# The differential heads' normed output tiles, made on GpSimd instead of VectorE

**Trace summary.** The page is one execution under the profiler, slowest core; times in us unless marked ns, Lnnn a source line. Parts: engine busy times, 40 slices in busy tenths (PEclk is TensorE's granted clock), DMA queues, the critical chain, the costliest instruction groups (busy, mean ns, idle before and its releaser), DMA issues.

```text
span 2921.8 us, 65781 instructions; the slowest of 8 cores (2899.4 to 2921.8 us)
## 1 busy us (share of the span) xinstructions
PE 2755.0 (94%) x23920; PEld 1643.7 (56%) x23920; DVE 1345.3 (46%) x3282; ACT 1248.4 (43%) x1705; POOL 592.3 (20%) x1074
## 2 busy tenths in 40 slices
PE   5899998999999999999978999999999999999998
PEld 3445567874444458448443555777744444674573
DVE  4755446774335221222776553566633442112237
ACT  4255588992223110220452655899922231102114
POOL 4510012222102110111356000222211021001113
PEclk9999999999999999999989999999999999999999
DMA  8334542215435674676563425322154466756762
GB/s 186 80 78 79 82 56 46 48 34 66 39 59 129 87 96 64 87 105 91 161 153 88 94 63 79 57 46 47 34 63 39 87 121 82 92 68 91 107 86 116
DMA packets 350700, 239.79 MB, mean 82 GB/s; under 512 B 153650, under 2 KB 323762, under 8 KB 350388
## 3 DMA queue, kind: packets, MB, share of 16 engines
q0 software_dynamic: 230240, 113.00, 31.1%
q1 hardware_dynamic: 120148, 122.58, 16.5%
HBM read 290.84 MB, written 33.55 MB: 111 GB/s over the span
## 4 chain that ended last, share of the span: by engine, by line
PE 77%; DVE 9%; issue 4%; DMA 4%; POOL 3%; ACT 2%; DVEq 0%; SPq 0%; POOLq 0%; ACTq 0%
PE ps L514 59%; PE ps L749 4%; PE ps L671 4%; PE ps L719 3%; PE ps L693 2%; DVE odf L1256 2%; ACT pt L979 1%; DVE odf L1263 1%; DVE odf L1244 1%; POOL fstat L1450 1%; PE ps L579 1%; DVE odn L1277 1%; PE ps L558 1%; DMA wslot<-w_ukv_v 1%; PE ps L647 1%
## 5 line engine op out<-in xcount | busy, mean ns | idle before, releaser
L514 PE MATMUL ps<-h2T,wslot 128*128 128x512 bf16 x2816 | 610.1, 379 | 0.1
L986 ACT ACTIVATE pt<-ps 128x1024 bf16<-128x1024 f32 x544 | 509.9, 1058 | 39.3 <-PE ps L719 35.2
L514 PEld LDWEIGHTS ps<-h2T,wslot 128*128 128x128 bf16 x2816 | 274.6, 98 | 329.6 <-issue 0.2
L514 PE MATMUL ps<-hT,wslot 128*128 128x512 bf16 x1792 | 414.2, 380 | 0.0
L1026 ACT ACTIVATE sg<-ps 128x512 f32<-128x512 f32 x176 | 105.1, 597 | 634.9 <-PE ps L514 634.9
L749 PE MATMUL ps<-V,pt 128*128 128x129 bf16 x4352 | 325.4, 222 | 31.2 <-DVE odf L1244 20.9
L979 ACT ACTIVATE pt<-ps 128x1024 bf16<-128x1024 f32 (+1 forms) x320 | 271.2, 894 | 183.3 <-PE ps L671 145.5
L1340 DVE TENSOR_TENSOR hid<-ps,sg 128x512 bf16<-128x512 f32 x176 | 121.6, 691 | 416.9 <-PE ps L514 416.9
L514 PE MATMUL ps<-wslot,hid 128*128 128x256 bf16 x2816 | 308.1, 273 | 0.0
L749 PEld LDWEIGHTS ps<-V,pt 128*128 128x128 bf16 x4352 | 255.3, 98 | 71.0 <-issue 42.9
L514 PEld LDWEIGHTS ps<-wslot,hid 128*128 128x128 bf16 x2816 | 275.1, 98 | 33.1
(11 more groups left out here) (154 smaller groups left out, 3391.4 us busy)
## 6 DMA issues: line engine op xcount, KB each, us to landing
wslot<-w_ffn_gate POOLq DMA_DIRECT2D x44, 512.0 KB, 5.8
wslot<-w_ffn_up POOLq DMA_DIRECT2D x44, 512.0 KB, 7.7
wslot<-w_ffn_down POOLq DMA_DIRECT2D x16, 1408.0 KB, 12.2
xsA<-x SPq DMA_DIRECT2D x32, 512.0 KB, 10.6
xsD<-x SPq DMA_DIRECT2D x32, 512.0 KB, 4.1
y<-ys SPq DMA_DIRECT2D x32, 512.0 KB, 2.7
scr<-stg SPq DMA_DIRECT2D x24, 512.0 KB, 3.0
rtab<-rope_tabs SPq DMA_DIRECT2D x32, 256.0 KB, 4.1
```

What stands on the lines that cost most here:

```text
L514: ins = e.matmul(out, lhsT=lh, rhs=rh, start=i == 0, stop=i == n - 1)
L986: e.activation(out=p[:], in_=pair(r), func=AF.Exp, scale=SC_D).then_inc(back[r], 1)
```

**Old kernel.**

| | us |
|---|---|
| median of 3 runs | 2934.62 |
| lowest and highest | 2924.24, 3237.76 |
| the profiled execution | 2923.32 |
| its span, slowest core | 2921.8 |
| PE / DVE / ACT / POOL busy | 2755.0 / 1345.3 / 1248.4 / 592.3 |

**Task.**

```python
def block(i):                                   # one block of 128 queries
    a1 = masked_softmax(q1 @ k1.T * scale, mask)
    a2 = masked_softmax(q2 @ k2.T * scale, mask)
    w = (a1 - lam * a2).astype(v.dtype)
    return w @ v                                # 128 x 128 per head
...
od = diff_attention(...)                        # 8 heads, 16 query blocks
od = rmsnorm(od, diff_subln[i]) * (1.0 - lam_init)
out_a = od.reshape(B, S, 1024) @ w_o_diff[i]
```

**Change tried.**

`block_out` leaves VectorE's program and comes into GpSimd's, directly behind `block_rstd`. There it is two `tensor_tensor` products over all four blocks instead of four fused `scalar_tensor_tensor`: the first multiplies `odf` in place by the root's factor, broadcast over 128 columns, the second multiplies by the gain and writes `odn`. GpSimd waits on its own semaphore between them.

```diff
@@ VectorE, differential stage
-                def block_out(g):
-                    c = 4 * (g % 4)
-                    e.wait_ge(f_rs, s * 32 + g + 1)
-                    if g >= 2:
-                        turned_d(e, s, g - 2)
-                    for i in range(4):
-                        ins = e.scalar_tensor_tensor(out=odn[g % 2][:, i, :], in0=odf[g % 2][:, i, 0, 0:128],
-                                                     scalar=fstat[:, 32 + c + i:33 + c + i], in1=gsub[:], op0=ALU.mult,
-                                                     op1=ALU.mult)
-                    ins.then_inc(f_out, 1)
...
                     elif n >= 4 and n % 4 == 0:
                         squares(n // 4 - 1, 2, 4)
-                    elif n >= 4 and n % 4 == 1:
-                        block_out(n // 4 - 1)
                 squares(31, 2, 4)
-                block_out(31)
@@ GpSimd
+            def block_out(s, g):
+                nonlocal own
+                c = 4 * ((s * 32 + g) % 4)
+                o = odf[g % 2][:, :, 0, 0:128]
+                if g >= 2:
+                    turned_d(e, s, g - 2)
+                e.wait_ge(f_rs, s * 32 + g + 1)
+                e.tensor_tensor(out=o, in0=o, in1=fstat[:, 32 + c:36 + c].unsqueeze(2).broadcast_to([128, 4, 128]),
+                                op=ALU.mult).then_inc(ps, 1)
+                own += 1
+                e.wait_ge(ps, own)
+                e.tensor_tensor(out=odn[g % 2][:], in0=o, in1=gsub[:].unsqueeze(1).broadcast_to([128, 4, 128]),
+                                op=ALU.mult).then_inc(f_out, 1)
...
                     for root in ROOTS.get(mask, ()):
                         block_rstd(s, root)
-                        e.wait_ge(f_rs, s * 32 + root + 1)
+                        block_out(s, root)
+                        e.wait_ge(f_out, s * 32 + root + 1)
```

**Outcome.** Slower: a run takes 0.55% more time than it did.

The changed kernel took 2938.88 us (median of 7 runs, 2937.45 to 2943.16) against 2928.07 us for the kernel before (median of 7 runs, the lowest 2919.20). The ratio of the two kernels is 1.0055, with a 95% interval of 1.0042 to 1.0069: slower by about 16 us.

A forecast was written before the change was run, and what follows sets the result against it. It took nearly full ScalarE to bound the differential stage. VectorE's relief of 7 to 10 us, late masks at +3 to +8 us and tails under 3 us summed to about 0 to -5 us against some 2929 us: 2926 us, range 2898 to 2958.

The forecast's parts named there:

- ScalarE limits the stage: Differential stage: ScalarE nearly full, idle 35.2 us before its exponentials, so a free VectorE returns at most 35.2 us, 1.2%.
- VectorE's relief is small: Differential stage: most of the relief is slack behind ScalarE; 7 to 10 us of TensorE's 20.9 us wait comes back.
- The size of the delay: GpSimd's two products, from a nearest product of 1273 ns, take about 2.9 us a group and move later masks back.
- The term that failed: Late masks hold TensorE up by 0.2 to 0.8 us in some groups: +3 to +8 us over 64 groups.
- the slack of the masks: Mask memset at 562.18 moves to about 565.1; TensorE uses the tile at 565.2, so it just meets its user.
- the ring of three score tiles: Between TensorE and ScalarE: where ScalarE is the limit, it hides most of TensorE's hold-up by late masks.
- The way to end slower: Late root input or 2 us GpSimd products: every mask 1 us late without slack, 64 us more, 2990 us; slower 0.07.
- the ends of the two stages: The two output tails, each one product later, add under 3 us.

**Why the prediction was wrong.**

The forecast was a small gain, 2926 us against some 2929 us. The kernel became slower by 0.55% (2938.88 us in the median, ratio 1.0055, interval 1.0042 to 1.0069). The time lies inside the stated range of 2898 to 2958 us; the direction is the other one.

**The main cause.** GpSimd works in program order, and the two products stand between the root and the next masks of the probabilities. The masks come late, and TensorE waits for them before its products with V: 33.2 us in 29 waits on one core, 34.2 us in the median of the eight, from nothing before. The wait for VectorE's copies fell by 14.1 us (20.9 to 6.8 us), so the two waits together grew by 19.1 us there. In the medians of the cores they grew by 20.9 us, and the differential stage of both sequences, from its first exponential to its last V product, grew by 21.8 us (551.9 to 573.7) in the profiled executions; by the ratio the kernel lost 16 us. With the products only moved behind the masks of three more steps, nothing else changed, the kernel took 0.9993 of the kernel before (interval 0.9966 to 1.0021), with a median mask wait of 0.7 us and a stage of 548.4 us. With two small powers put behind each root of the kernel before, which delay the masks by about as much and leave VectorE its work, TensorE waited 24.4 us for the masks and the stage took 572.8 us; the ratio, 1.0033 (0.9999 to 1.0067), points the same way but does not clear noise.

**That ScalarE limits the stage and VectorE's relief is small.** The forecast gave back 7 to 10 us, a third to a half of TensorE's 20.9 us of waiting for VectorE. With the relief alone, the products on GpSimd cut to 4 of 128 columns, that wait fell by more, 13.0 us, but two runs took 2910.11 and 2911.01 us against a median of 2917.06 us: 6 to 7 us. That the relief is small held, and most of it did stay hidden behind ScalarE, whose idle time fell by 2.6 us. But this term can't be added to that of the masks, as the sum did. The two waits cover each other: with late masks alone the wait for VectorE fell to 11.5 us without any relief, so beside late masks there was only part of it left to win.

**The size of the delay.** The masks' delay was forecast at 2.9 us a group from a product of 1273 ns. Measured: products of 1055 and 1182 ns, and the first mask 2.69 us behind the root's last step instead of 0.17 us, a delay of 2.5 us. This step was right, a little on the safe side.

**The term that failed: what the delay costs, put at 3 to 8 us.** It had two faults. The first is that the slack of the masks was read from one group, at 562 us. For that group the estimate was right: the late mask just met its user, and TensorE waited 0.23 us for it. Eight microseconds earlier the same trace showed a root behind which four masks came within 2 us; there TensorE stopped for 1.80 us after the change. Of 64 groups, 29 showed such a wait, 1.1 us each in the mean, where 0.2 to 0.8 us was forecast. The second is the claim that the ring of three score tiles would hide most of it. TensorE makes scores and V products in one order, so a V product that waits for its mask also holds back the scores behind it. In the medians of the cores the waits for masks and for VectorE's copies together rose from 20.4 us to 41.3 us, by 20.9 us, and ScalarE's idle time before the exponentials from 32.4 us to 57.5 us, by 25.1 us. None of the long waits was hidden: the delay alone, with the two small powers, made the stage 20.9 us longer, where 3 to 8 us was forecast. The short waits were another matter. The 20.9 us of waits for VectorE in the kernel before came in 59 pieces of 0.35 us in the mean, and the relief alone, which took 13.0 us of them away, moved ScalarE's idle time by only 2.6 us.

**The way to end slower.** It was named, late masks with no slack, but at 1 us for each of 64 groups (64 us). The mechanism was this one, without the conditions that the forecast tied to it: GpSimd's products took 1.06 and 1.18 us, not 2 us. Fewer than half of the groups paid, and the end was at 16 us.

**The sum.** Its terms were -7 to -10 us, +3 to +8 us and up to +3 us for the ends of the two stages, which gives -10 + 3 = -7 us to -7 + 8 + 3 = +4 us. The sum was written as 0 to -5 us, so a small loss was within its own terms and dropped out. The ends of the stages cost nothing that shows: TensorE's wait there for the transposed output tiles went from 1.6 us to 1.7 us in the median of the cores.

**The granted clock.** TensorE's mean granted clock over the first sequence's stage was 0.99 on core 2 before and 0.97 after, and 0.99 again with the masks first. It goes with the waits; what it adds to them was not measured by itself, and with 20.9 us more of waits in a stage that grew by 21.8 us there is little left for it.

**To carry to other kernels.**

Before moving work to an idle engine, look at what that engine does next in its own order, who waits for it, and how close it already comes; take the tightest of many groups, not one. In a loop where one engine both feeds the limit and consumes from it, a ring on the feeding side hides short waits of the consuming side and not long ones: here waits of 0.35 us each hardly reached the limit, and waits of 1.1 us each came out there whole. Work without a close reader, as the output tile here, belongs behind the work that has one, up to the end of the stage, where it has a close reader too. When the terms of a sum have ranges, add the ranges.

**What the runs showed of the hardware.**

A GpSimd product and a VectorE instruction that reads two operands from SBUF don't run side by side. With two idle GpSimd products started along with VectorE's `scalar_tensor_tensor`, whose inputs are both in SBUF, its mean went from 347 ns to 738 ns and its longest from 353 ns to 1227 ns, and the kernel took 1.0325 of its time. Copies from PSUM in the same stage were not touched (420 ns and 416 ns). Even a VectorE instruction of 4 elements a partition is held up until the product ends: with the products moved behind the masks, its mean went from 222 ns to 569 ns, and 46 of the 53 that started inside a product ended within 22 ns of it. A reciprocal with one operand from SBUF, inside the same products, kept its 204 ns. TensorE's wait for VectorE was 26.1 us in that order, against 7.9 us with the products cut to 4 columns. Why that order only reached the kernel before and not the 2910 us of the cut products stays open. In the profiled executions the stages of the two are of nearly one length (548.4 and 547.6 us), so they do not show the hold-up as the reason; TensorE's wait for the last output tiles behind the stage, 4.5 us against none, is a part that does show. In the changed kernel itself the collision was rare (the same small instruction: median 222 ns, longest 1205 ns in 64).

The Trainium skill states this in the page "SBUF — State Buffer", section "Who interferes with whom": a VectorE instruction with two SBUF inputs contends with a GpSimd instruction that reads SBUF, the shared pair of ports is an exclusive lock, and an instruction with at most one SBUF input, outside the modes that use both ports, is free of it. The trace agrees: 738 ns against 347 ns for the first kind, 416 ns against 420 ns (the copies) and 204 ns both times (the reciprocal) for the second.

A power of 4 elements a partition takes GpSimd 1008 ns, nearly as long as a product of 512 elements (1055 ns), so its time is no guide to how much an instruction moves.
